# A modulation stage merged into the projection stage behind it, context's rows without their unread columns, and scan masks of 64 columns

## The chip, the cores and the metric

The kernel runs on one core of a Trainium2 chip. The metric is the device time of one execution in microseconds (us). A core has TensorE (PE: matrix products), VectorE (DVE), ScalarE (ACT), GpSimd (POOL) and SyncE (SP), which here only issues transfers. PEld is TensorE's loading of the stationary operand.

## What is computed

One layer over 2048 latent tokens with 256 context tokens ahead of them. The modulation is a row of 6 x 1024 numbers for each of two condition vectors; the projections of the modulated, normalised tokens feed two kinds of recurrent scans; then come a readout and a mixture of experts.

```python
mod = silu(c) @ w_mod + b_mod                 # latent tokens: sh1, sc1, g1, sh2, sc2, g2
modc = silu(c_ctx) @ w_mod + b_mod            # context: only csh1, csc1 are used
h = layer_norm(x) * (1.0 + sc1) + sh1
hc = layer_norm(ctx) * (1.0 + csc1) + csh1
p, pc = h @ w_in, hc @ w_in                   # 2560 HGRN2 columns (q, i, zf, zb, g), 1728 RWKV columns
# RWKV columns: r, k, v (512 each), two decay and one "a" low rank (32 each), gate low rank (96)
# context only starts the scans: o_c and y_c, the scans' outputs over context, are dropped
o_c, s_c = hgrn2_chunk_scan(q_c, k_c, v_c, f_c, 0);  o_l, _ = hgrn2_chunk_scan(q_l, k_l, v_l, f_l, s_c)
y_c, st_c = rwkv7_scan(*sin_c, 0);                   y_l, _ = rwkv7_scan(*sin_l, st_c)
out = concat([hgrn2_readout(o_l, g_l), rwkv7_readout(y_l, r, k, v, g)]) @ w_out
```

For context the state needs k, v and the decays, so that its q, g and r columns and its RWKV gate are read by nothing that reaches the output.

## The kernel before

The program is a row of stages, each with its own tiles and semaphores, with a barrier of all engines between them: modulation, RWKV projection, HGRN projection with preparation, scans, readout, experts, combine. The change touches the first four.

**Modulation** (L124 to L229). SP loads c and c_ctx, the lower bound's logits, `w_mod` in three blocks of 8 MiB (eight transfers each), the bias rows, then stores zero pads and spare rows. TensorE multiplies each block into an accumulator of its own; VectorE adds the bias, and SP stores 2 x 6144 numbers as `S["mod"]`.

**RWKV projection** (L541 to L760). `S["mod"]`'s shift and scale are read back as columns. Tokens come in nine groups of 256; group 0 is context. For each group VectorE forms the statistics and normalises (`norm`; POOL makes the reciprocal roots), TensorE turns the tile (`turn`), ScalarE and VectorE modulate halves of it into `hT`, and TensorE makes 14 outputs of 8 products each (`products`), which VectorE and ScalarE copy out in turns (`outputs`). POOL stores `hT` and the outputs (`stores`). TensorE's written order is turn 0, turn 1, products 0, turn 2, products 1, turn 3, and so on; VectorE's is norm and modulation of group g + 1, then the copies of group g. SP also loads `w_hg`, the HGRN columns of `w_in`, here.

**HGRN projection and preparation** (L863 to L1300). Each group has 16 slots of HGRN outputs in the order of `HG_OUTS` (four q, four z, two i, four z, two g; i and g are two slots wide). Beside them runs the preparation of the RWKV operands, two steps of 128 tokens for each group: SP loads `raw`, VectorE mixes neighbours (`shift`), ScalarE takes tanh and sigmoid, TensorE multiplies, and a chain through VectorE and ScalarE follows. The instructions of both are merged on each engine by written times, so that each engine runs them in a fixed order.

**Scans** (L1676). VectorE first forms masks (`masks`, L237): 128 x 128 masks of seven levels for two directions, masks "before" and "up to", and then the copies of 64 columns which the scans read. Then it clears the states, and both scans start.

## Time and profile before

| | us |
|---|---|
| median of 3 runs (4879.82 to 4886.01) | 4881.15 |
| the profiled execution | 4879.35 |
| its span, first to last instruction | 4877.7 |
| from the span's start to RWKV's first product | 121.7 |
| to HGRN's first product | 641.5 |
| to the scans' first product | 1469.3 |

The stages run one after the other, so that a stage that ends earlier moves all that follows. In the timeline a line gives start and duration, engine and line of code, operation, the tile written and the tiles read, shapes and count, and in brackets the engine's idle time just before with what ended it. A transfer's line is the time of its issue, not of its landing.

### The profile page before, as it was taken

Reading aid. Unit: us, or ns where it says so; the run is one execution under the profiler, and the core shown is the slowest. Engines: PE = TensorE matmul, PEld = TensorE weight load, DVE = VectorE, ACT = ScalarE, POOL = GpSimd, SP = SyncE. Lnnn points to the kernel's source line nnn. Section 1 sums busy time; section 2 is a strip of 40 time slices with the busy share of each in tenths; the row PEclk is TensorE's granted clock in tenths of the full one; section 3 lists DMA queues with packets and bytes.
Section 4 is the critical chain, followed back from the end, with each engine's and each line's share of the span. In section 5 each row is a group of like instructions: output and inputs, shape, how many; then the busy total and the mean of one; then the engine's idle time right before and its main releaser. Section 6 shows DMA issues by size and latency. Waiting matters only on the chain. (4 is left out here: it accounts for less than half of the span.)

```text
span 4877.7 us, 121761 instructions
## 1 busy us (share of the span) xinstructions
PE 4263.4 (87%) x46754; PEld 2903.1 (60%) x46754; DVE 2149.1 (44%) x3961; ACT 1193.9 (24%) x3062; POOL 1490.9 (31%) x1863
## 2 busy tenths in 40 slices
PE   2999979999987898888888885887699999998997
PEld 0777856667657888888888883444333333333333
DVE  1111146777754555555555554888311111111115
ACT  0000034444433333333343332322000000000000
POOL 0000001111113565656565563442422222221220
PEclk7999989999999999999999997988799999999999
DMA  9411145665652322232322225442776899999877
GB/s 291 176 64 55 46 150 190 201 198 195 203 160 78 96 78 89 76 98 77 98 76 80 78 76 164 137 135 88 286 301 241 358 385 388 381 391 402 336 283 293
DMA packets 320464, 914.75 MB, mean 188 GB/s; under 512 B 72336, under 2 KB 171024, under 8 KB 270640
## 3 DMA queue, kind: packets, MB, share of 16 engines
q1 hardware_dynamic: 266192, 759.98, 44.2%
q0 software_dynamic: 46944, 131.97, 7.5%
q10 hardware_dynamic: 6912, 16.78, 0.9%
q8 instruction: 319, 5.23, 0.5%
q14 instruction: 97, 0.79, 0.1%
HBM read 951.09 MB, written 209.17 MB: 238 GB/s over the span
## 5 line engine op out<-in xcount | busy, mean ns | idle before, releaser
L2525 PE MATMUL exp_gate_up<-exp_w_gate,exp_rows_and_rowsT 128*64 128x512 f32 x1664 | 741.7, 602 | 51.2 <-DMA exp_w_up<-in_moe_w_up_dram 50.1
L2525 PE MATMUL exp_gate_up<-exp_w_up,exp_rows_and_rowsT 128*64 128x512 f32 x1664 | 742.5, 603 | 0.0
L2525 PEld LDWEIGHTS exp_gate_up<-exp_w_gate,exp_rows_and_rowsT 128*64 128x64 f32 x1664 | 229.0, 139 | 536.7 <-issue 536.5
L1584 POOL TENSOR_TENSOR rw_A_level<-rw_A_rho_beta,const_level_masks 128x256 f32<-128x256 f32 x432 | 371.5, 880 | 490.4 <-DVE rw_A_rho_beta L1603 294.1
L744 PE MATMUL rwp_product<-rwp_hT,rwp_w_rw 128*128 128x256 f32 (+1 forms) x2016 | 444.7, 384 | 0.0
L744 PEld LDWEIGHTS rwp_product<-rwp_hT,rwp_w_rw 128*128 128x128 f32 (+1 forms) x2016 | 381.4, 190 | 61.5
L897 PE MATMUL hgp_product<-hgp_hT,const_w_hg 128*128 128x256 f32 x1728 | 393.7, 383 | 15.8 <-DMA hgp_hT<-s_hT 15.8
L2476 DVE TENSOR_TENSOR exp_hidden<-exp_hidden,exp_gate_up 64x512 f32<-64x512 f32 x104 | 71.9, 692 | 750.8 <-ACT exp_hidden L2457 750.8
L2550 PE MATMUL exp_down<-exp_w_down,exp_hiddenT 128*64 128x512 f32 x1664 | 380.0, 598 | 1.4
L897 PEld LDWEIGHTS hgp_product<-hgp_hT,const_w_hg 128*128 128x128 f32 x1728 | 326.5, 192 | 70.5 <-DMA hgp_hT<-s_hT 16.2
L1620 DVE TENSOR_TENSOR rw_inverse<-rw_inverse,rw_inverse_bank 128x512 f32<-128x512 f32 x288 | 197.2, 685 | 316.6 <-PE rw_inverse_bank L1494 315.4
L2457 ACT ACTIVATE exp_hidden<-exp_gate_up 64x512 f32<-64x512 f32 x104 | 61.3, 589 | 974.8 <-PE exp_gate_up L2525 974.8
L2434 POOL DMA_INDIRECT s_yb<-exp_out,exp_row_slot x104 | 103.8, 998 | 612.9 <-PE exp_rows_turned L2510 486.5
L1491 PE MATMUL rw_inverse_bank<-rw_inverse,rw_X 64*64 64x64 f32 x5760 | 236.5, 221 | 35.7 <-ACT rw_X L1544 22.4
L894 PE MATMUL hgp_product<-const_w_hg,hgp_hT 128*128 128x512 f32 x576 | 253.4, 595 | 2.0 <-DVEq L882 2.0
L2079 PE MATMUL read_projected<-read_w_out,read_mixT 128*128 128x512 f32 x512 | 237.2, 624 | 4.5 <-DVE read_w_out L1944 2.9
L1544 ACT ACTIVATE rw_X<-rw_inverse_bank 128x256 f32<-128x256 f32 x360 | 135.6, 381 | 425.2 <-PE rw_inverse_bank L1483 418.7
L1483 PE MATMUL rw_inverse_bank<-rw_inverse,rw_A_level 64*64 64x64 f32 x5760 | 216.9, 222 | 19.9 <-DVE rw_inverse L1620 11.5
L1491 PEld LDWEIGHTS rw_inverse_bank<-rw_inverse,rw_X 64*64 64x64 f32 x5760 | 200.3, 135 | 53.3 <-issue 45.0
L2550 PEld LDWEIGHTS exp_down<-exp_w_down,exp_hiddenT 128*64 128x64 f32 x1664 | 121.3, 136 | 184.9 <-issue 178.9
L2525 PEld LDWEIGHTS exp_gate_up<-exp_w_up,exp_rows_and_rowsT 128*64 128x64 f32 x1664 | 229.0, 139 | 0.0
L1494 PE MATMUL rw_inverse_bank<-rw_X,rw_inverse 64*64 64x64 f32 x4608 | 192.4, 218 | 26.2 <-issue 26.1
(401 smaller groups left out, 7711.0 us busy)
## 6 DMA issues: line engine op xcount, KB each, us to landing
exp_w_gate<-in_moe_w_gate_dram SPq DMA_DIRECT2D x208, 1024.0 KB
exp_w_up<-in_moe_w_up_dram SPq DMA_DIRECT2D x208, 1024.0 KB
exp_w_down<-in_moe_w_down_dram SPq DMA_DIRECT2D x104, 2048.0 KB
s_rw_in<-prep_operands SPq DMA_DIRECT2D x72, 514.0 KB, 4.1
rw_operands<-s_rw_in SPq DMA_DIRECT2D x72, 514.0 KB, 5.3
rw_tokens<-s_rw_tm SPq DMA_DIRECT2D x144, 192.0 KB, 6.1
hg_qkf<-s_hg_in SPq DMA_DIRECT2D x36, 768.0 KB, 7.9
mod_w<-in_w_mod_dram SPq DMA_DIRECT2D x24, 1024.0 KB, 26.1
```

The source lines that it names most:

```text
L744: mm = nc.tensor.matmul(mp[o % 2][0:width, 0:GROUP], w_in[:, k, c0 - 5 * D_HG:c0 - 5 * D_HG + width], hT[b][:, k, :], start=(k == 0), stop ...
L894: mm = nc.tensor.matmul(self.mp[o % 4][:], self.hT[b][:, k, j * P:(j + 1) * P], self.w[:, k, c0:c0 + D_HG], start=(k == 0), stop=(k == KD ...
L897: mm = nc.tensor.matmul(self.mp[o % 4][:, 0:GROUP], self.w[:, k, c0:c0 + P], self.hT[b][:, k, :], start=(k == 0), stop=(k == KD - 1))
L1483: i = nc.tensor.matmul(self.pa[d][q, 0, j, :], self.al[d][l % 2][q, j, :], self.rt[u][d][q, 1, j, :], start=True, stop=True)
L1491: i = nc.tensor.matmul(self.pa[d][q, 0, j, :], self.x[d][q, j, :], self.rt[u][d][q, 0, j, :], start=True, stop=True)
L1494: i = nc.tensor.matmul(self.pa[d][q, 1, j, :], self.rt[u][d][q, 0, j, :], self.x[d][q, j, :], start=True, stop=True)
L1544: nc.scalar.activation(self.x[d][:], self.pa[d][:, 0], ACT.Copy).then_inc(s["x_ready"], 1)
L1584: nc.gpsimd.tensor_tensor(self.al[d][l % 2][:], self.ar[u][d][:, :, 0, :], self.K["lvc"][:, d, l, :].unsqueeze(1).broadcast_to([P, NPAIR, ...
L1620: V.tensor_tensor(rt[:], rt[:], self.pa[d][:], ALU.add).then_inc(s["r_ready"], 1)
L2079: mm = self.nc.tensor.matmul(self.py[j][:], self.mT[:, k, :], self.w_out[:, k, j * 512:(j + 1) * 512], start=(k == 0), stop=(k == KD - 1))
L2525: i = nc.tensor.matmul(pgu[u][q:q + BLK], xT[:, k, r * BLK:(r + 1) * BLK], w[r][:, k, :], start=(k == 0), stop=(k == KD - 1))
L2550: i = nc.tensor.matmul(pd[u][c * 64 + x:c * 64 + x + BLK], hT[u][:, k, x:x + BLK], wd[r][:, k, c * 512:(c + 1) * 512], start=(k == 0), sto ...
```

## The change

1. The modulation is no stage any more. A class `Modulation` puts its instructions into the RWKV projection's engine programs. `w_mod` goes block by block through the tile of `w_hg`, which is loaded after the third block has been used. Block 0 (shift and scale 1) is multiplied between turn 0 and turn 1; its four rows are turned by TensorE, and VectorE adds the bias, which is loaded as columns, into `cols`. Blocks 1 and 2 are multiplied between products 0 and turn 2, and between products 1 and turn 3; VectorE adds their bias before it normalises the next group, and POOL stores them later.
2. For context's group four of 14 RWKV outputs (r) and the gate output, and four q and two g outputs of the HGRN projection, are left out, with their copies; q and g are set to zero. The preparation clears those parts of `raw` and loads the rest.
3. The masks are formed on the 64 columns that are read; the 128-column ones are gone.

```diff
+    def load_w(self, sp, b):
+        if b > 0:
+            sp.wait_ge(self.s["part_done"], b)
+        for k in range(KD):
+            sp.dma_start(self.w[:, k, :], self.A["w_mod"][0, k * P:(k + 1) * P, b * 2 * D:(b + 1) * 2 * D]).then_inc(self.got[k // 2], 16)
+    def load_rest(self, sp):
...
+        for r in range(2):
+            sp.dma_start(self.bias[:, r].rearrange("p j k -> p (j k)"), A["b_mod"][0, 0:2 * D].rearrange("(c p) -> p c", p=P)).then_inc(s["bias_loaded"], 16)
+        for d in range(2):
+            for l in range(2):
+                sp.dma_start(self.lbl[:, d, l, :], A["hg_lb_logits"][d, l].rearrange("(h p) -> p h", p=P)).then_inc(s["lb_loaded"], 16)
...
+    def store(self, pool):
...
+        pool.wait_ge(s["rows_added"], 8)
+        for j in range(4):
+            pool.dma_start(self.places(self.S["mod"])[j][:, 1:3], self.row[32 * j:32 * j + 2]).then_inc(s["rows_stored"], 16)
...
+    def dve_start(self, dve):
...
+        dve.wait_ge(s["sigmoid_done"], 1)
+        nc.vector.tensor_tensor(self.cs[:].rearrange("p k r -> p r k"), self.cols[:], self.sg[:], ALU.mult).then_inc(s["silu_done"], 1)
+        dve.wait_ge(s["lb_loaded"], 64)
...
+        dve.wait_ge(s["lb_exp_done"], 1)
...
+    def dve_copy(self, dve):
...
+        dve.wait_ge(s["part_done"], 1)
...
+        for j in (0, 2):
+            q = slice(32 * j, 32 * j + 2)
+            nc.vector.tensor_copy(self.first[q, :], self.acc[q, :]).then_inc(s["part_copied"], 1)
...
+    def dve_columns(self, dve, cols, ready):
...
+        dve.wait_ge(s["part_turned"], 1)
+        dve.wait_ge(s["bias_loaded"], 32)
...
+        for r in range(2):
+            for j in range(2):
+                i = nc.vector.scalar_tensor_tensor(halves(cols, r, j), by_row[:, 1 - r, 2 * j:2 * j + 2], float(j), halves(self.bias, r, j), ALU.add, ALU.add)
+        i.then_inc(ready, 1)
+    def dve_rows(self, dve, b):
...
+        dve.wait_ge(s["part_done"], b + 1)
+        for j in range(4):
+            q = slice(32 * j, 32 * j + 2)
+            nc.vector.tensor_tensor(self.row[q, b - 1, :], self.acc[q, :], self.row[q, b - 1, :], ALU.add).then_inc(s["rows_added"], 1)
+    def pe(self, pe, b):
...
+        for k in range(KD):
+            if k % 2 == 0:
+                pe.wait_ge(self.got[k // 2], 32 * (b + 1))
+            for j in range(4):
+                mm = nc.tensor.matmul(self.acc[32 * j:32 * j + 2, :], self.cs[:, k, :], self.w[:, k, j * 512:(j + 1) * 512],
+                                      start=(k == 0), stop=(k == KD - 1))
...
 def masks(nc, m, K):
...
+        for h in range(2):
+            q = slice(h * RW_C, (h + 1) * RW_C)
+            o.link(nc.vector.tensor_tensor(xi[q, :], si[q, q], ti[q, q], ALU.bitwise_xor))
+            nc.vector.tensor_tensor(order[q, 0, :], tf[q, q], sf[q, q], ALU.is_gt)
+            nc.vector.tensor_tensor(order[q, 1, :], sf[q, q], tf[q, q], ALU.is_gt)
...
-        for l in range(7):
-            o.link(nc.vector.tensor_tensor(xf[:], ge[:, l, :], ge[:, l + 1, :], ALU.subtract))
-            for d in range(2):
-                o.link(nc.vector.tensor_tensor(K["lvl"][:, d, l, :], xf[:], order[:, d, :], ALU.mult))
+        o.link(nc.vector.tensor_tensor(only[:], ge[:, 0:6, :], ge[:, 1:7, :], ALU.subtract))
+        for d in range(2):
+            o.link(nc.vector.tensor_tensor(K["lvc"][:, d], only[:], order[:, d, :].unsqueeze(1).broadcast_to([P, 6, RW_C]), ALU.mult))
...
+        dead = lambda g, o: isinstance(g, int) and g == 0 and (o < 4 or o == NO - 1)
...
+                mod.load_c(sp)
                 load_x(0, 0)
+                mod.load_w(sp, 0)
+                mod.load_rest(sp)
...
                 load_x(2, 0)
+                mod.load_w(sp, 1)
+                mod.pads(sp)
+                mod.load_w(sp, 2)
+                load_x(3, 1)
+                load_x(4, 0)
+                sp.wait_ge(mod.s["part_done"], 3)
                 for k in range(KD):
                     sp.dma_start(K["w_hg"][:, k, :], A["w_in"][0, k * P:(k + 1) * P, 0:5 * D_HG]).then_inc(s["hg_w_loaded"], 16)
...
+                mod.store(pool)
                 stores(NG - 2, 1)
                 stores(NG - 1, 0)
...
                 def ahead(g, b, half, row):
...
                     norm(g, b)
...
+                    if isinstance(g, int) and g == 0:
+                        mod.dve_copy(dve)
+                        mod.dve_columns(dve, cols, s["cols_ready"])
+                        dve.wait_ge(s["cols_ready"], 1)
                     turn(g, b, half, row)
...
+                mod.dve_start(dve)
                 ahead(0, 0, 0, 0)
                 ahead(1, 1, 0, 1)
                 outputs(0, 0, 0)
+                mod.dve_rows(dve, 1)
                 ahead(2, 0, 1, 1)
                 outputs(1, 1, 0)
+                mod.dve_rows(dve, 2)
...
                 turn(0, 0)
+                mod.pe(pe, 0)
+                mod.pe_turn(pe)
                 turn(1, 1)
                 products(0, 0)
+                mod.pe(pe, 1)
                 turn(2, 0)
                 products(1, 1)
+                mod.pe(pe, 2)
...
+def unused(g, kind):
+    return isinstance(g, int) and g == 0 and kind in "qg"
...
-STAGES = [modulation, rw_projection, hg_projection_and_prep, scans, readout, experts, combine]
+STAGES = [rw_projection, hg_projection_and_prep, scans, readout, experts, combine]
```

The pads, the spare rows and the remaining bias rows are issued in `pads`, between blocks 1 and 2. The logits' exponential on ScalarE and the products that follow it on VectorE are otherwise the same instructions as before.

## Rows read from the trace of the kernel before

**Rows 1.** The page's first part: TensorE's busy time, share and instructions.

```profile
PE 4263.4 (87%) x46754; PEld 2903.1 (60%) x46754; DVE 2149.1 (44%) x3961; ACT 1193.9 (24%) x3062; POOL 1490.9 (31%) x1863
```

**Rows 2.** Busy time in stretches: length, engines, granted clock, DMA share, GB/s.

```profile
6.00:9.00 3.00, 0.00 (x0) 0.00 (x0) 1.20 (x8) 1.72 (x3) 0.00 (x0) 1.00 0.78 303
...
12.00:15.00 3.00, 0.00 (x0) 0.00 (x0) 0.00 (x0) 0.00 (x0) 0.00 (x0) 1.00 1.01 426
...
69.00:90.00 21.00, 8.44 (x64) 1.54 (x56) 7.79 (x12) 0.00 (x0) 0.00 (x0) 0.74 1.55 17
```

**Rows 3.** Timeline, 0 to 100 us: start, duration, instruction, idle before and releaser.

```profile
2.08 2.22 SPq L154 DMA_DIRECT2D mod_lb_logits<-in_hg_lb_logits_dram  x4
...
27.55 8.97 PE L226 MATMUL mod_acc<-mod_w,mod_c_silu 128*2 128x512 f32 x64 [27.55 <-DMA mod_w<-in_w_mod_dram]
...
35.06 0.10 PEld L226 LDWEIGHTS mod_acc<-mod_w,mod_c_silu 128*2 128x2 f32 x4 [0.33 <-issue]
...
42.43 7.48 SPq L160 DMA_DIRECT2D mod_row<-in_b_mod_dram  x8
...
68.55 5.71 DVE L216 TENSOR_TENSOR mod_row<-mod_acc,mod_row 2x512 f32<-2x512 f32 x8 [60.04 <-DMA mod_row<-in_b_mod_dram]
...
77.52 2.84 DVE L216 TENSOR_TENSOR mod_row<-mod_acc,mod_row 2x512 f32<-2x512 f32 x4 [3.26 <-PE mod_acc L226]
...
94.76 2.45 SPq L572 DMA_DIRECT2D rwp_mod_cols<-s_mod  x4
...
99.08 0.17 DVE L701 TENSOR_SCALAR rwp_mod_cols<-rwp_mod_cols 128x16 f32<-128x16 f32 x1 [18.72 <-DMA rwp_mod_cols<-s_mod]
```

**Rows 4.** Timeline, 100 to 172 us: the first groups of the RWKV projection.

```profile
102.71 0.69 DVE L668 BATCH_NORM_STATS2 rwp_stats<-rwp_x 128x6 f32<-128x512 f32 x1 [3.46 <-DMA rwp_x<-in_ctx_dram]
...
107.26 3.26 PE L730 MATMUL rwp_turned<-const_ident,rwp_x 128*128 128x128 f32 x16 [29.82 <-DVE rwp_x L678]
...
108.45 2.91 ACT L639 ACTIVATE rwp_hT<-rwp_turned,rwp_mod_cols 128x128 f32<-128x128 f32 x8 [100.65 <-PE rwp_turned L730]
...
118.19 3.67 PE L730 MATMUL rwp_turned<-const_ident,rwp_x 128*128 128x128 f32 x16 [7.68 <-DVE rwp_x L678]
...
121.66 49.49 PE L744 MATMUL rwp_product<-rwp_hT,rwp_w_rw 128*128 128x256 f32 x224
```

**Rows 5.** Timeline, 171 to 180 us: the gap between two groups.

```profile
171.88 1.77 POOL L614 DMA_DIRECT2D s_rw_ctx<-rwp_rw_out  x2 [53.71 <-ACT rwp_rw_out L648]
...
175.74 3.67 PE L730 MATMUL rwp_turned<-const_ident,rwp_x 128*128 128x128 f32 x16 [4.60 <-DVE rwp_x L678]
```

**Rows 6.** Timeline, 645 to 750 us: second projection stage, context's group.

```profile
650.77 2.03 DVE L1159 TENSOR_TENSOR prep_mixed<-prep_raw 128x1792 f32<-128x1792 f32 x1 [28.10 <-DMA prep_raw<-s_rw_ctx]
...
665.41 5.77 PE L897 MATMUL hgp_product<-hgp_hT,const_w_hg 128*128 128x256 f32 x16
...
722.69 2.03 DVE L1166 TENSOR_TENSOR prep_mixed<-prep_raw 128x1792 f32<-128x1792 f32 x1 [0.25 <-DVEq L1239]
...
730.96 13.90 PE L894 MATMUL hgp_product<-const_w_hg,hgp_hT 128*128 128x512 f32 x32
...
736.03 2.02 DVE L1176 TENSOR_TENSOR prep_mixed<-prep_mixed,prep_raw 128x1792 f32<-128x1792 f32 x1 [0.24 <-DVE prep_bonus L1243]
...
748.24 1.37 PE L1112 MATMUL prep_bank<-prep_tanh_w,prep_low_rank_w 32*128 32x128 f32 x13
```

**Rows 7.** Timeline, 1453 to 1470 us: masks at the start of the scans.

```profile
1453.72 0.23 DVE L255 CAST mask_s_float<-mask_s_index 128x128 f32<-128x128 int32 x1 [0.48 <-POOL mask_expert_index L249]
...
1463.85 0.62 DVE L275 TENSOR_TENSOR const_level_masks<-mask_xor_float,mask_s_before_t 128x128 f32<-128x128 f32 x2
...
1468.43 0.06 DVE L289 MEMSET const_chunk_starts<- 128x4 f32 x1
...
1468.53 0.72 ACT L365 ACTIVATE hg_logf<-hg_qkf,const_eps 128x512 f32<-128x512 f32 x1 [0.64 <-DMA hg_v<-s_hg_v]
...
1469.31 1.97 PE L1462 MATMUL rw_inverse_bank<-rw_operands 64*64 64x64 f32 x32 [27.76 <-DVE const_spare L1384]
```

More of the change, by code:

```diff
@@ L239, in masks @@
     si, ti = m.sb("s_index", [P, P], I32), m.sb("t_index", [P, P], I32)
-    xi = m.sb("xor", [P, P], I32)
-    sf, tf, xf = m.sb("s_float", [P, P]), m.sb("t_float", [P, P]), m.sb("xor_float", [P, P])
-    ge = m.sb("xor_at_least", [P, 8, P])
-    order = m.sb("s_before_t", [P, 2, P])
+    xi = m.sb("xor", [P, RW_C], I32)
+    sf, tf, xf = m.sb("s_float", [P, P]), m.sb("t_float", [P, P]), m.sb("xor_float", [P, RW_C])
+    ge, only = m.sb("xor_at_least", [P, 7, RW_C]), m.sb("xor_level", [P, 6, RW_C])
+    order = m.sb("s_before_t", [P, 2, RW_C])
     bi = m.sb("expert_index", [P, N_EXP], I32)
@@ L267, in on_dve @@
         nc.vector.memset(K["weight"][:], 0.0)
[L268 to L286 removed]
+        nc.vector.memset(K["one"][:], 1.0)
+        o.link(nc.vector.memset(K["first"][:], 1.0))
         nc.vector.memset(K["first"][:, 0, :, 0:1], 0.0)
@@ L569, in _ @@
             def _(sp):
-                for r, (src, c0) in enumerate(((1, 0), (0, 0))):
-                    for j in range(2):
-                        sp.dma_start(cols[:, r, j, :], S["mod"][src, (c0 + j) * D:(c0 + j + 1) * D].rearrange("(k p) -> p k", p=P)).then_inc(s["cols_loaded"], 16)
                 def load_x(g, b):
@@ L593, in _ @@
                 sp.wait_ge(s["hg_w_loaded"], 16 * KD)
+                sp.wait_ge(mod.s["pads_stored"], 16 * 5)
             @block.gpsimd
@@ L610, in stores @@
                     ctx_group = isinstance(g, int) and g == 0
-                    for lo, hi, rows in ((0, 12, P), (12, 14, GATE_LORA)):
+                    for lo, hi, rows in ((4, 12, P), (12, 13, GATE_LORA)) if ctx_group else ((0, 12, P), (12, 14, GATE_LORA)):
                         dst = S["rw_ctx"] if ctx_group else S["rw_lat"]
@@ L898, in pe @@
                                           start=(k == 0), stop=(k == KD - 1))
-            mm.then_inc(s["product_done"], 1)
+            mm.then_inc(s["product_done"], 3 if (kind, j) == ("z", 7) and unused(g, "g") else 1)
 def by_pair(t):
@@ L973, in load @@
         sp.sem_inc(self.K["turns"], 1)
-        for lo, hi, rows in ((0, 12, P), (12, 14, GATE_LORA)):
-            if isinstance(q, int) and q < 2:
+        ctx = isinstance(q, int) and q < 2
+        for lo, hi, rows in ((4, 12, P), (12, 13, GATE_LORA)) if ctx else ((0, 12, P), (12, 14, GATE_LORA)):
+            if ctx:
                 dst, src = self.raw[0:rows, lo:hi, 0:P + 2], self.S["rw_ctx"][lo:hi, 0:rows, q * P:q * P + P + 2]
@@ L1017, in pool_start @@
         o = Order(pool, s["order_pool"])
-        o.link(nc.gpsimd.memset(self.raw[GATE_LORA:, 12:14, :], 0.0))
+        o.link(nc.gpsimd.memset(self.raw[:, 0:4, :], 0.0))
+        o.link(nc.gpsimd.memset(self.raw[:, 13, :], 0.0))
+        o.link(nc.gpsimd.memset(self.raw[GATE_LORA:, 12, :], 0.0))
         o.link(nc.gpsimd.memset(self.mu[GATE_LORA:, 12:14], 0.0))
```

276 lines of the change are left out of this document (148 added, 128 removed).

## The prediction, made before the change was run

> **What bounds the kernel now.** I read the page first: TensorE is busy 87% of the span [rows 1], so only time in which TensorE stands, or work taken from TensorE itself, can be won. Then I read the timelines of the three stretches which the change touches, each for what TensorE waits for. In the first 107 us it is hardly used: three bursts of modulation products behind three 8 MiB blocks of weights, then the two halves of the modulation's end (rows stored, read back) and context's load [rows 2, 3, 4]. From 121.66 us on it runs the RWKV products; between two groups it waits 4.6 us for the next group's normalisation [rows 4, 5]. In the second projection stage TensorE and the chain of the preparation (VectorE and ScalarE) nearly keep pace with each other [rows 6]. At the start of the scans TensorE waits for VectorE alone, which forms masks [rows 7].
>
> The sum is made against the profiled execution: 4879.35 us, a span of 4877.7 and 1.65 around it. The median of the runs shown, 4881.15, is 1.8 above it.
>
> **Part 1, the start, worked out in order of time.** The new order of SP's queue is: c and c_ctx, context's two tiles, modulation block 0, the bias as columns, the four logit vectors, then w_in.
>
> Block 0's weights: today the first product starts at 27.55 [rows 3]. Leaving out the logits saves 2.2 us of issue [rows 3], the two context tiles put 1.05 MB ahead, 2.5 us at the 426 GB/s of the streaming [rows 2]: about 27.8.
>
> The trap is the logits. VectorE's new `dve_start` waits for them before it normalises anything, TensorE's first instructions are context's transposes, which want the normalised tile, and only then come block 0's products. So when do the logits land? Today the bias rows are issued from 42.43 on behind the third block, and VectorE, for which the first sum was ready at 36.5 (27.55 + 8.97), gets them only at 68.55 [rows 3], when 24 MiB have passed (59 us at 426 GB/s). A load queued behind weights on SP lands after them. The Trainium skill, "DMA: Bandwidth & Descriptors", section "Queues, rings and completion order", says that on each DMA engine descriptors are consumed in ring order; the trace agrees with 68.55. The same section warns that completion is not first in, first out when a later transfer runs on fewer engines; by that the logits could be early, which is the first rival below.
>
> Behind block 0 lie two bias loads of 2048 four-byte elements and four of 512: 6144 elements. The nearest price: four loads of 1024 elements each, issued from 94.76, released VectorE at 99.08 [rows 3], 4.3 us with the first latency in it; pure issue was 2.45, 0.6 us per 1024, so 3.7 us for 6144 is the lower end. The upper end is the stretch from 69 to 90 us, in which the queue moved 17 GB/s [rows 2]: the pads and spare rows, by their shapes some 15,600 pieces of 4 to 256 bytes, took these 21 us, so 8.3 us for 6144. I take 4.5: logits at 32.3.
>
> Then, step by step: eight small VectorE operations, 1.2 us in sum [rows 2], and ScalarE's exponential, 1.6 with the hand-overs: 33.9. Context's normalisation to the first transpose, 4.55 (102.71 to 107.26) [rows 4]: 38.5. Sixteen transposes, 3.3: 41.8. Block 0's products took 8.97 [rows 3], part of them at half clock; 64 matmuls in 16 passes of 0.43 each [rows 3] are 6.9 at the full clock and 13.8 at half. Here they follow the transposes without a pause, so 7.5: 49.3. Two copies of 2x512 (0.71 each, a quarter of the four additions' 2.84 [rows 3]), 1.5; four transposes 1.0; four tiny column sums 0.8: 52.6. Context's modulation, 2.9 on ScalarE [rows 4] and about 2.6 on VectorE: 55.5. VectorE then normalises group 1, 4.5: 59.8, and from its transposes to the first product are 3.5 us (118.19 to 121.66) [rows 4]: 63.3. All of w_in (7.1 MB, 17 us) has landed by about 52.
>
> Context's RWKV products: 14 outputs took 49.49 [rows 4], 3.5 each, the first a little more because the clock has just risen. Five of the later ones go, 17.3 us, and 32.2 remain: they end at 95.5 instead of 171.15. Gain so far 75.6.
>
> **Part 2, what the merge gives back.** Blocks 1 and 2 of the modulation are now multiplied between groups. Today the gap from the last product to the next transpose is 4.60 us [rows 5]. After: 6.9 for 64 matmuls at the full clock, 0.1 to hand over, four additions 2.84 on VectorE [rows 3], and only then the normalisation, 4.55, because VectorE holds it in program order behind the additions: 14.4. That is 9.8 more, twice: 19.6 given back. Their weights cost nothing: block 1 is issued when block 0 is multiplied (49) and lands near 73, needed at 95; block 2 is issued at about 102 and lands near 125, needed at 164. The cover is 22 and 39 us; beyond it each microsecond counts fully. The pads and the spare rows, 21 us of the queue today, lie between the two and use the same cover. w_hg (10.5 MB, 25 us) now starts near 170 and is wanted at 641 less the gain.
>
> The four stores of the rows move to POOL's queue, between the stores of one group and the reciprocal root of a later group that TensorE waits for. Two stores of large tiles took 1.77 there [rows 5]; four take 3.5 at that price, and nothing if the group's own waits cover them. These are small, two rows each, so I take 2.3, once. Net gain of the first stage: 75.6 - 19.6 - 2.3 = 53.7.
>
> **Part 3, the second projection stage.** Four q outputs and two g outputs of context go from TensorE. The first q lies in a wait for the first preparation and frees nothing. The second (5.77) stands right ahead of the preparation's norm product [rows 6]: the whole chain behind it moves up by 5.8. The third and fourth (7.0) then only open a wait, because the chain through VectorE and ScalarE paces the transposes behind them. The two g, 13.9 us [rows 6], stand ahead of the next group: TensorE would come to the third preparation at 748.24 - 5.8 - 13.9 = 728.5. But that preparation's shift ran on VectorE from 722.69 to 738.05 [rows 6] almost without a pause; 5.8 earlier it ends at 732.2, and with the tanh 732.6. So 15.6 passes on. Bounds: 5.8 if the g's find no taker, 19.8 if all of it does. The first preparation waits for `raw` at 650.77 [rows 6]; nine tiles in place of fourteen are 0.3 MB less: 0.9 more. Together 16.5. POOL's longer clearing of `raw` (about 1 us more, done near 641) is covered by that same wait.
>
> **Part 4, the masks.** From 1453.72 to 1468.43 VectorE makes masks, then clears the state, and TensorE's first product follows at 1469.31 [rows 7]. After the change the pairs of 128-column level masks, 0.62 each [rows 7], go, seven of them, with their differences and copies; what is left is some 30 operations, most on 64 columns, 6.9 us by the same rows (estimates from the 128-column price: an unlinked one 0.13, a linked one 0.24, the three on 384 columns 0.6, the 1024-column clear 0.9). VectorE is done 7.9 us sooner. The HGRN sums, which VectorE takes up 5 us after the first products, then come up against the logarithms, the second of which ScalarE only starts at 1468.53 when its load lands [rows 7], and wait about 1 us. I take 6.8; lower end 3 (operands late), upper end 8.
>
> **Sum.** 53.7 + 16.5 + 6.8 = 77.0 us; 4879.35 - 77 = 4802.4. With the median a little above the profile: 4803 us.
>
> **Rivals.**
> 1. The logits land early. Then context is normalised and transposed before block 0, whose last quarter of products ends 3.4 us after 27.8; copies, columns and modulation bring 37.3; group 1's tile (behind the first half of w_in) lands near 39, its products start at 47. The end of group 0 moves from 95.5 to 79: 4787. Against it: 68.55 [rows 3].
> 2. The second projection stage does not pass its gain on: the chain, not TensorE, sets its pace from the first preparation on, and only a few us remain of 16.5: 4818. For it: the third and fourth q find no taker even in my working; against it: TensorE had no pause at 748.24 itself.
> 3. The small-element loads run at the slow end and block 0's products wholly at 1.2 GHz: 3.8 + 6.2 more, with the masks at their lower end 3.8: 4817. With rival 2 on top, 4832.
> 4. Slower than before: block 2 is late. SP stands in the issue of the pads and spare rows before it may issue block 2, and TensorE waits for it before group 3 with everything behind it. Each us beyond 164 counts; it takes a landing at 241 in place of 125 to cancel the 77 us. The 21 us that the pads take now speak against it.
>
> TensorE's waits at two gaps grow from 4.60 to 7.5 us of standing still. That adds nothing through the clock: the sixteen transposes took 3.67 after a wait of 7.68 and 3.67 after one of 4.60 [rows 4, 5].
>
> **Chances and range.** The sum as worked out 0.64 (its own range 4793 to 4814), early logits 0.09 (4787), stage two keeps its gain 0.12 (4818), slow loads and clock 0.10 (4817 to 4832), slower 0.03, no change 0.02. Range for 8 in 10: 4786 to 4823. This kernel's measurement tells apart about 0.2%, 10 us: faster 0.95, same 0.02, slower 0.03.
>
> **What would show it.** In the profile after: VectorE's first normalisation waits for the logits until about 32 and runs before block 0's products, which start near 42 (rival 1: normalisation before 10); context's products end near 95; two gaps of about 14 us around blocks 1 and 2; the third preparation's product 15 us closer to the first; the scans' first product about 9 us after their masks begin instead of 15.6. I am wrong if SP's queue serves the logits early, or if stage two's length shrinks by less than 10.

## The result, and the profile after

The changed kernel takes 4847.6 us (median of 6 runs, 4832.1 to 4852.9), the kernel before on the same chip 4880.5 (6 runs, 4866.9 to 4886.0): ratio 0.9928, 95% interval 0.9907 to 0.9949. It is faster by some 33 us. The prediction said 77, 4803 us, with a range up to 4823: too much, and the time lies outside. The profiled execution took 4846.38 us, its span is 4844.8.

First the start, as in [rows 3 to 5]: the timeline of the changed kernel.

```profile
7.39 19.82 SPq L165 DMA_DIRECT2D rwp_mod_bias<-in_b_mod_dram  x2
27.25 3.69 SPq L168 DMA_DIRECT2D rwp_lb_logits<-in_hg_lb_logits_dram  x4
33.72 0.17 DVE L227 TENSOR_TENSOR rwp_lb_max<-rwp_lb_logits 128x8 f32<-128x8 f32 x1 [28.68 <-DMA rwp_lb_logits<-in_hg_lb_logits_dram]
...
39.71 3.41 PE L805 MATMUL rwp_turned<-const_ident,rwp_x 128*128 128x128 f32 x16 [39.71 <-DVE rwp_x L746]
43.05 7.05 PE L277 MATMUL rwp_mod_acc<-const_w_hg,rwp_c_silu 128*2 128x512 f32 x64
...
63.72 31.32 PE L823 MATMUL rwp_product<-rwp_hT,rwp_w_rw 128*128 128x256 f32 x144 [0.33 <-DVEq L766]
...
94.97 7.05 PE L277 MATMUL rwp_mod_acc<-const_w_hg,rwp_c_silu 128*2 128x512 f32 x64
...
102.60 2.84 DVE L263 TENSOR_TENSOR rwp_mod_row<-rwp_mod_acc,rwp_mod_row 2x512 f32<-2x512 f32 x4 [7.10 <-PE rwp_mod_acc L277]
109.93 3.68 PE L805 MATMUL rwp_turned<-const_ident,rwp_x 128*128 128x128 f32 x16 [7.91 <-DVE rwp_x L746]
...
176.99 3.65 PE L805 MATMUL rwp_turned<-const_ident,rwp_x 128*128 128x128 f32 x16 [7.59 <-DVE rwp_x L746]
...
465.15 2.21 POOL L203 DMA_DIRECT2D s_mod<-rwp_mod_row  x4
...
469.64 3.48 PE L805 MATMUL rwp_turned<-const_ident,rwp_x 128*128 128x128 f32 x16 [7.28 <-DVE rwp_x L746]
```

Each step of parts 1 and 2 can be read off: the logits at 33.7 (forecast 32.3), context's transposes at 39.7 (38.5), block 0's products at 43.05 for 7.05 (41.8, 7.5), the first RWKV product at 63.7 (63.3), the end of context's products at 95.0 (95.5). Behind blocks 1 and 2 TensorE waits 7.91 and 7.59 us for the normalisation; at 469.64, behind the stores on GpSimd's queue (465.15), 7.28 in place of the 5.08 us of the same gap before, 2.2 us for which 2.3 had been set. That gap in the kernel before:

```profile
524.38 3.64 PE L730 MATMUL rwp_turned<-const_ident,rwp_x 128*128 128x128 f32 x16 [5.08 <-DVE rwp_x L678]
```

Then the second projection stage, as in [rows 6]: first TensorE's products for the first and the second preparation in the kernel before, then TensorE and VectorE in the changed kernel.

```profile
659.53 2.42 PE L1112 MATMUL prep_bank<-prep_tanh_w,prep_low_rank_w 32*128 32x128 f32 x13 [12.18 <-ACT prep_tanh_w L1040]
...
702.97 1.37 PE L1112 MATMUL prep_bank<-prep_tanh_w,prep_low_rank_w 32*128 32x128 f32 x13
```

```profile
602.97 2.42 PE L1218 MATMUL prep_bank<-prep_tanh_w,prep_low_rank_w 32*128 32x128 f32 x13 [33.15 <-ACT prep_tanh_w L1146]
...
641.14 1.37 PE L1218 MATMUL prep_bank<-prep_tanh_w,prep_low_rank_w 32*128 32x128 f32 x13
...
677.25 5.58 PE L1000 MATMUL hgp_product<-hgp_hT,const_w_hg 128*128 128x256 f32 x16 [7.96 <-DVEq L981]
682.75 1.37 PE L1218 MATMUL prep_bank<-prep_tanh_w,prep_low_rank_w 32*128 32x128 f32 x13
...
857.87 5.40 PE L1000 MATMUL hgp_product<-hgp_hT,const_w_hg 128*128 128x256 f32 x16 [2.32 <-DVEq L981]
```

```profile
674.19 2.03 DVE L1282 TENSOR_TENSOR prep_mixed<-prep_mixed,prep_raw 128x1792 f32<-128x1792 f32 x1 [0.25 <-DVE prep_bonus L1349]
676.36 0.35 DVE L960 TENSOR_SCALAR hgp_k_out<-hgp_sig,const_one_minus_lb 128x256 f32<-128x256 f32 x1
676.63 0.41 DVE L961 TENSOR_SCALAR hgp_f_out<-hgp_sig,const_one_minus_lb,const_lb 128x256 f32<-128x256 f32 x1
```

The second preparation comes 5.3 us closer to the first (5.8 forecast), the third 8.9 (15.6 forecast). VectorE's shift ended 5.3 us earlier against the first preparation, near the 5.8 forecast; but TensorE had still to multiply context's last z output, and its bank was freed only at 677.04, behind the last piece of the shift. It waited 7.96 us, and the product then took 5.58 at the lower clock.

The masks, as in [rows 7]: TensorE waits 20.20 us ahead of its first product of the scans, 27.76 before, so 7.6 us less for a forecast of 6.8.

```profile
1410.31 1.97 PE L1568 MATMUL rw_inverse_bank<-rw_operands 64*64 64x64 f32 x32 [20.20 <-DVE const_spare L1490]
```

So far the steps hold, but the gain does not last. Start of the same instruction in both traces (in parentheses the forecast gain):

| Point | before | after | gain |
|---|---|---|---|
| last RWKV product | 625.3 | 569.4 | 55.9 (53.7) |
| third preparation | 748.24 | 682.75 | 65.5 (70.2) |
| last product of the second stage | 1441.0 | 1389.5 | 51.5 (70.2) |
| first product of the scans | 1469.31 | 1410.31 | 59.0 (77.0) |
| last product with the state in the scans' chains | 2951.4 | 2914.6 | 36.8 (77) |
| last product with the experts' up weights | 4747.5 | 4714.4 | 33.1 (77) |

Fourteen microseconds go behind the third preparation, 22 in the scans, where the change touches nothing that TensorE computes (and 3.7 behind them, which no run here explains). The stretches show where to look: length, busy time of PE, PEld, DVE, ACT and POOL, granted clock, DMA share and GB/s; first before, then after.

```profile
2000.00:2200.00 200.00, 178.23 (x4503) 165.30 (x4502) 109.18 (x191) 77.33 (x202) 118.02 (x136) 1.00 0.29 88
2200.00:2400.00 200.00, 176.17 (x4554) 162.95 (x4556) 110.55 (x194) 74.78 (x200) 123.56 (x148) 1.00 0.29 82
```

```profile
2000.00:2200.00 200.00, 178.51 (x4549) 165.62 (x4550) 103.76 (x185) 71.14 (x191) 114.12 (x140) 0.97 0.27 78
2200.00:2400.00 200.00, 173.72 (x4132) 160.00 (x4129) 100.09 (x181) 68.30 (x177) 104.40 (x126) 0.96 0.29 89
```

TensorE is as busy as before, but its granted clock is 0.96 to 0.97, where it was 1.00. The waits of TensorE in that part of the scans (waiting line, releaser: us in total, times, longest) name the place; before, then after.

```profile
PE rw_inverse_bank L1460 <- issue: 15.7, 6, 3.0
```

```profile
PE rw_inverse_bank L1566 <- issue: 47.6, 20, 4.8
```

L1460 and L1566 are the same line, the first in the body of the scans' loop; "issue" is a wait for which the profile shows no releaser. Of the 47.6 us, 31.5 stand at the six jumps of the loop, the other 16.1 in the middle of its body, where the same line runs again. The head of the loop, where the hardware has just jumped back, in both timelines:

```profile
2093.87 1.06 PE L478 MATMUL hg_state_psum<-hg_v,hg_k_tokens 128*128 128x128 f32 x8
2097.24 1.96 PE L1460 MATMUL rw_inverse_bank<-rw_operands 64*64 64x128 f32 x32 [2.31 <-issue]
```

```profile
2033.04 1.06 PE L530 MATMUL hg_state_psum<-hg_v,hg_k_tokens 128*128 128x128 f32 x8
2038.39 1.08 PE L1566 MATMUL rw_inverse_bank<-rw_operands 64*64 64x128 f32 x7 [4.30 <-issue]
2041.42 2.93 PE L1566 MATMUL rw_inverse_bank<-rw_operands 64*64 64x128 f32 x25 [1.95 <-issue]
```

One wait of 2.31 us before; after, 4.30 us, seven matmuls, 1.95 us, and the other 25 matmuls at half the clock. Over the six jumps of the loop it is 2.3 to 3.0 us before; after, 1.6 to 4.8 and then 1.7 to 2.4 more. What could TensorE wait for there? The profiles' lists of DMA queues (packets, MB, share) hold one for instructions; before, then after:

```profile
q8 instruction: 319, 5.23, 0.5%
```

```profile
q8 instruction: 342, 5.60, 0.5%
```

5.60 MB in 342 packets is 16 KB each. When one of them has landed, TensorE goes on: at the 12 jumps of the two kernels its first product starts 1.7 to 1.9 us after the end of a fetch, and in the changed kernel's scans all 34 other waits of over 1 us without a releaser, 56.5 us in sum, end 1.2 to 2.0 us after one, though fetches start only every 4.8 us (median). So these are waits for code.

The Trainium skill, "Runtime: NRT & Kernel Launch", section "Instruction fetch mechanics", says that instructions are refilled in blocks of 16 KiB, 256 instructions, and that a taken branch to a target which is not held forces a fetch before the engine can go on; the packets and the wait at the loop's head agree. The same section of the Trainium skill calls the crossing of a block's end mostly hidden; here 28 of the 34 waits, 44 us in sum, stand behind a fetch away from the jumps, and the measurement decides.

The change takes 172 traced matmuls (344 instructions with their weight loads) from TensorE's program ahead of the scans' loop. Modulo 256 that moves all later code by 88 instructions (with the waits and drains that the trace records it is 342, so 86). **Theory A**: the loops lose by where their code now lies in the fetched pieces. **Rival B**: the clock falls by the moment at which a pause happens to come, or by the tiles' new addresses in SBUF; the code has no part in it.

### The profile page after: what moved, and what is told of

It is laid out like the page before. It is cut to its first block and busy times, and to the rows that moved or that the text cites. A ratio compares the mean times of both kernels' runs of the same rounds, so it can differ in the third digit from the quotient of the medians.

```text
span 4844.8 us, 121360 instructions
## 1 busy us (share of the span) xinstructions
PE 4251.3 (88%) x46582; PEld 2901.3 (60%) x46582; DVE 2133.4 (44%) x3931; ACT 1190.9 (25%) x3055; POOL 1490.3 (31%) x1870
## 5 line engine op out<-in xcount | busy, mean ns | idle before, releaser
L823 PE MATMUL rwp_product<-rwp_hT,rwp_w_rw 128*128 128x256 f32 (+1 forms) x1936 | 424.4, 382 | 0.3 <-DVEq L766 0.3
L823 PEld LDWEIGHTS rwp_product<-rwp_hT,rwp_w_rw 128*128 128x128 f32 (+1 forms) x1936 | 364.2, 189 | 58.9 <-issue 0.7
L1000 PE MATMUL hgp_product<-hgp_hT,const_w_hg 128*128 128x256 f32 x1664 | 382.7, 385 | 14.1 <-DVEq L981 11.0
L1000 PEld LDWEIGHTS hgp_product<-hgp_hT,const_w_hg 128*128 128x128 f32 x1664 | 316.0, 193 | 67.6 <-issue 14.0
L997 PE MATMUL hgp_product<-const_w_hg,hgp_hT 128*128 128x512 f32 x544 | 240.7, 598 | 1.9 <-DVEq L981 1.9
L1589 PEld LDWEIGHTS rw_inverse_bank<-rw_inverse,rw_A_level 64*64 64x64 f32 x5760 | 194.7, 136 | 27.6 <-issue 18.0
```

Of the source, the lines that this page charges most:

```text
L823: mm = nc.tensor.matmul(mp[o % 2][0:width, 0:GROUP], w_in[:, k, c0 - 5 * D_HG:c0 - 5 * D_HG + width], hT[b][:, k, :], start=(k == 0), stop ...
L997: mm = nc.tensor.matmul(self.mp[o % 4][:], self.hT[b][:, k, j * P:(j + 1) * P], self.w[:, k, c0:c0 + D_HG], start=(k == 0), stop=(k == KD ...
L1000: mm = nc.tensor.matmul(self.mp[o % 4][:, 0:GROUP], self.w[:, k, c0:c0 + P], self.hT[b][:, k, :], start=(k == 0), stop=(k == KD - 1))
L1589: i = nc.tensor.matmul(self.pa[d][q, 0, j, :], self.al[d][l % 2][q, j, :], self.rt[u][d][q, 1, j, :], start=True, stop=True)
```

## The experiments

Times are medians of 4 runs (10 for the masks alone), ratios are to the kernel before in the same session (4877.3, 4874.5 and 4872.0 us in three sessions); such a ratio is not that of the two medians and differs from it by up to 0.002.

**The code moved, forth and back.** To the changed kernel instructions are added in TensorE's first idle time; each waits for a semaphore that is up already, and the build puts two such waits into one instruction:

```diff
                 pe.wait_ge(mod.s["ident_ready"], 1)
+                for _ in range(176):
+                    pe.wait_ge(mod.s["ident_ready"], 1)
```

> The changed kernel with 88 more instructions on TensorE (waits on a semaphore that is already up), all in its first idle time, so that its later code lies where the code of before lies, counted modulo 256 instructions (16 KB, the size of the pieces in which the trace shows instructions being fetched). Theory A (the loss in the second projection stage and in the scans comes from where the loops' first instructions fall in those pieces: after the jump back TensorE runs a few instructions and waits for the next piece, and its clock falls): the waits without a releaser at the head of the scans' loop go from 4.3 + 1.9 us to about 2.5 once, an iteration of the scans takes about 170 us in place of 175.7, the clock falls in the scans a few times in place of 23, and the time is 20 to 35 us below the changed kernel's 4847.6: 4812 to 4828. Rival B (the clock falls by the moment at which a pause happens to come, or by where the tiles lie in SBUF): 4832 to 4853, as before this edit, and the iteration stays at 175 us.

Measured: 4803.1 us (4793.3 to 4813.1), ratio 0.9842, interval 0.9826 to 0.9859, lower still than theory A's 4812 to 4828. An iteration of the scans takes 170.0 us, where the changed kernel's takes 175.5 and that of before 169.9. The loop's head is that of before, one wait and no second:

```profile
2029.88 1.06 PE L530 MATMUL hg_state_psum<-hg_v,hg_k_tokens 128*128 128x128 f32 x8
2033.12 3.13 PE L1568 MATMUL rw_inverse_bank<-rw_operands 64*64 64x128 f32 x32 [2.18 <-issue]
```

and the granted clock comes back, in the same stretches, to 0.98 and 0.99 (1.00 before); it falls 14 times in the scans, 20 times in the changed kernel, where theory A expected a few:

```profile
2000.00:2200.00 200.00, 179.29 (x4494) 165.84 (x4490) 105.55 (x190) 70.17 (x187) 111.16 (x136) 0.99 0.31 94
2200.00:2400.00 200.00, 176.75 (x4568) 164.96 (x4570) 108.62 (x188) 77.73 (x204) 121.60 (x142) 0.98 0.25 73
```

The same 336 waits (168 instructions) in the modulation of the kernel before put its code where the changed kernel's lies:

```diff
                 pe.wait_ge(silu_sem, 1)
+                for _ in range(336):
+                    pe.wait_ge(silu_sem, 1)
```

> The kernel before with 168 more instructions on TensorE in its first idle time, so that its later code lies where the changed kernel's lies, modulo 256 instructions; nothing else. Theory A (code position): it becomes slower by 20 to 40 us, 4900 to 4920, an iteration of the scans takes about 175 us in place of 169.8, and waits of over 3.5 us stand at the head of the scans' loop. Rival B (moments of the pauses, SBUF addresses): 4880 within 10 us and the iteration stays at 170.

Measured: 4906.6 us (4897.6 to 4914.7), ratio 1.0067, 1.0050 to 1.0084. It waits 3.8 to 4.5 us at five of six heads and 1.6 to 2.4 more behind 8 matmuls; one head:

```profile
2101.89 1.12 PE L1462 MATMUL rw_inverse_bank<-rw_operands 64*64 64x128 f32 x8 [4.38 <-issue]
2104.92 2.83 PE L1462 MATMUL rw_inverse_bank<-rw_operands 64*64 64x128 f32 x24 [1.91 <-issue]
```

Its profiled run, the fastest of the four, lost 10.4 us in the second stage but only 4.3 in the scans, less than expected (an iteration takes 173.5 us, 175 expected). The packets of the instruction queue follow the place in both directions, 318 for the changed kernel with its code moved back and 344 for the kernel before moved:

```profile
q8 instruction: 318, 5.21, 0.5%
q8 instruction: 344, 5.64, 0.5%
```

Both directions together decide for A: nothing but TensorE's code moved. B keeps the spread between runs of one kernel.

**The masks alone**, in the kernel before; TensorE's code is untouched.

```diff
-        nc.vector.tensor_scalar(ge[:, l, :], xf[:], float(1 << l), None, ALU.is_ge)
...
+        o.link(nc.vector.tensor_scalar(ge[:, l, :], xf[:], float(1 << l), None, ALU.is_ge))
```

> The kernel before with the changed masks alone; TensorE's code is untouched. If the masks are worth what the sum says, the first product of the scans comes 6.8 us closer to the end of the second projection stage, and the time is 4873; theory A expects iterations of 170 us as in the kernel before, since the code has not moved. A rival by which the smaller masks themselves (their place in SBUF, the operand of GpSimd's multiplications) slow the scans expects iterations of about 175 us and a time of 4890 to 4905.

Measured: 4869.2 us (4859.0 to 4879.6, 10 runs) against 4877.3; ratio 0.9993, 0.9981 to 1.0006, which does not tell it from no change. The profile does: TensorE's wait ahead of the scans is 20.20 us, as in the changed kernel.

```profile
1465.34 1.12 PE L1456 MATMUL rw_inverse_bank<-rw_operands 64*64 64x64 f32 x16 [20.20 <-DVE const_spare L1378]
```

The scans last as long as before (1484 us), so the smaller masks do not slow them. But the clock falls 13 times in them, 6 times in the kernel before, and the second stage took 5.3 us longer, both with the same TensorE code at the same place: so much differs between two executions.

**The logits first.**

```diff
                 load_x(0, 0)
+                mod.load_logits(sp)
                 mod.load_w(sp, 0)
```

> The changed kernel with the four logit vectors issued ahead of the weights of block 0 instead of behind them; TensorE's code is untouched. If VectorE's wait for the logits at the start (to 33.7 us) sets the chain, context is normalised and turned while the weights still come, block 0's products end near 36 us, the first RWKV product comes near 50 in place of 63.7, and the time falls by 10 to 15 us: 4833 to 4838. By theory A the scans lose the same 5 to 6 us an iteration as in the changed kernel (the code has not moved), although everything comes 13 us earlier; by rival B the number of falls of the clock changes with the moments, and with it the time by up to 30 us either way.

Measured: 4822.9 us (4815.4 to 4843.7), ratio 0.9904, 0.9878 to 0.9930. The timeline:

```profile
8.77 0.17 DVE L230 TENSOR_TENSOR rwp_lb_max<-rwp_lb_logits 128x8 f32<-128x8 f32 x1 [3.90 <-DMA rwp_lb_logits<-in_hg_lb_logits_dram]
...
36.15 0.39 DVE L256 SCALAR_TENSOR_TENSOR rwp_mod_cols<-rwp_mod_turned,rwp_mod_bias 128x8 f32<-128x8 f32 x4 [1.21 <-PE rwp_mod_turned L288]
...
43.71 0.69 DVE L740 BATCH_NORM_STATS2 rwp_stats<-rwp_x 128x6 f32<-128x512 f32 x1 [4.50 <-DMA rwp_x<-in_x_dram]
...
48.17 3.67 PE L809 MATMUL rwp_turned<-const_ident,rwp_x 128*128 128x128 f32 x16 [12.05 <-DVE rwp_x L750]
52.18 31.55 PE L827 MATMUL rwp_product<-rwp_hT,rwp_w_rw 128*128 128x256 f32 x144 [0.33 <-DVEq L770]
```

The logits come 25 us earlier, the first RWKV product 11.5: then group 1's tile, queued behind block 0 and half of w_in, is what is late (VectorE has it at 43.71, TensorE waits 12.05 us). Rival 1 had put that product at 47. The double wait at the loops' heads stays, as A says. The medians fall by 25 us, more than the 11.5 of the start; with a spread of 28 us that rest is not explained (in the profiled run, the fastest of the four, the scans are 11 us shorter than in the changed kernel's).

**Both.**

> The changed kernel with both edits: the logit vectors ahead of block 0's weights, and 88 more instructions on TensorE in its first idle time. If the two add up (the logits brought the end of the RWKV products 10.5 us closer, the code's place 44 us in the medians), the time is 10.5 below the 4803.1 of the kernel with the code's place alone: 4792, within the spread of that one (4783 to 4803). By theory A the iteration of the scans is 170 us and one wait of 2 to 3 us stands at the head of their loop. Rival: the better time of the kernel with the logits first (4822.9) came in part from the moments at which the clock falls, which the moved code replaces; then nothing is added beyond the 10.5, or less.

Measured: 4803.0 us (4800.2 to 4805.6), ratio 0.9856, 0.9835 to 0.9877. Of the 10.5 us of the start 9.2 are in the trace (last RWKV product at 557.9, 567.1 with the code's place alone), but the scans lasted 6.5 us longer than in the kernel with the code's place alone, and the medians are equal. The rival holds.

**Other places**, by the same edit.

> The changed kernel with 24 more instructions on TensorE in its first idle time. In the changed kernel 7 weight loads and 7 matmuls of the scans' loop run after the jump back before TensorE waits a second time, so that with the waits and register instructions between them about 20 instructions are left in that piece; 24 more put the loop's first instruction at the start of a piece. Theory A: one wait at the head, no second one; the iteration of the scans at about 170 us, the time 4800 to 4825. Rival B (the place does not matter, any shift gave what the kernel with 88 gave by chance): no order by place; then 4790 to 4850 without the second wait having gone.

Measured: 4828.8 us (4821.6 to 4837.4), ratio 0.9903, 0.9879 to 0.9927. The second wait is gone, as expected, but the first is 3.2 us or more at four of six heads, and the time lies just above the 4800 to 4825 expected: the place of the loop's first instruction is not all.

```profile
2037.69 3.31 PE L1568 MATMUL rw_inverse_bank<-rw_operands 64*64 64x128 f32 x32 [3.60 <-issue]
```

> The changed kernel with 216 more instructions on TensorE in its first idle time: the first instruction of the scans' loop then stands about 60 instructions ahead of the end of a piece, where it is about 20 in the changed kernel and 190 in the kernel before. Theory A: the second wait is still there, shorter by the time of the 40 instructions more that run meanwhile (0.7 us at 17 ns each, 256 in the 4.5 us between two fetches), so about 1 us in place of 1.7 to 1.95; the clock falls less often, the time is between the two others: 4815 to 4840. If the second wait is as long as in the changed kernel, or gone, the reading of the pieces is wrong.

Measured: 4821.0 us (4816.8 to 4836.9), ratio 0.9901, 0.9873 to 0.9929. One head shows 2.18 us, 27 matmuls and 0.84 us, as expected; the next one 4.44 us and no second wait. At the other four the second wait is 0.5 to 1.7 us.

The records of the instruction queue explain the long first wait. Fetches around one jump, start to end, and TensorE's first product behind it (us):

```
kernel           fetches                                            first product
before           2091.0-2092.1  2094.1-2095.3  2097.6-2098.9        2097.24
changed          2033.8-2035.0  2034.4-2036.6  2038.7-2040.0        2038.39
changed + 88     2027.1-2028.2  2030.3-2031.3  2033.4-2034.8        2033.12
changed + 24     2033.1-2034.4  2033.8-2035.9  2038.0-2039.1        2037.69
```

A fetch takes 1.1 us (median of some 280 in the scans). In each row TensorE starts 1.8 to 1.9 us after the second fetch has ended; at all 84 heads of the 14 kernels it is 1.7 to 2.5 us. Where the second fetch starts within 1 us of the first (19 heads), it takes 1.8 to 2.4, and TensorE stands 2.2 to 4.8 us, median 4.0; where they are 2.9 us or more apart (60 heads), 1.8 to 4.4, median 2.4. By its place the first is the piece that follows the end of the loop and the second the target of the jump: so the place of the jump counts too. The records do not name the pieces; this reading is inferred.

**Context's order in the second stage** (code at 88).

```diff
+    if isinstance(g, int) and g == 0:
+        kind, j, _ = HG_OUTS[o]
+        if kind == "q" or (kind == "z" and j < 4):
+            return 0.001 * o
+        return 0.20 + 0.98 * sum(2 if HG_OUTS[i][0] == "i" else 1 for i in range(8, o) if HG_OUTS[i][0] != "g") / 16
```

> The changed kernel with its code moved by 88 as above, and in the second projection stage context's group of the HGRN products stands in another order: its first four z outputs ahead of the first preparation's products, and those behind them correspondingly earlier on TensorE, ScalarE and VectorE; nothing is left out. If the third preparation came only 9.6 us closer, where 16.5 were forecast, because TensorE waits 7.96 us for VectorE, which frees the product banks only behind the pieces of its shift, that wait goes, and the four products (14 us) run in the 33 us in which TensorE stands ahead of the first preparation: the third preparation comes 6 to 14 us earlier against the first, and the time is 4803.1 less that: 4789 to 4797. Rival: the third preparation is set by the end of VectorE's shift (676.2 us) and tanh alone; then at most 6 us are won, and where context's outputs only push VectorE's shift back, nothing: 4797 to 4805.

Measured: 4801.3 us (4797.9 to 4803.5), ratio 0.9849, 0.9829 to 0.9870: no gain.

```profile
584.96 16.80 PE L1007 MATMUL hgp_product<-hgp_hT,const_w_hg 128*128 128x256 f32 x64 [16.86 <-DMA hgp_hT<-s_hT]
...
665.12 5.62 PE L1007 MATMUL hgp_product<-hgp_hT,const_w_hg 128*128 128x256 f32 x16
678.62 2.42 PE L1225 MATMUL prep_bank<-prep_tanh_w,prep_low_rank_w 32*128 32x128 f32 x13 [7.88 <-ACT prep_tanh_w L1153]
```

The four products now run ahead of the first preparation (601.68), and the last z is out of the way; the third preparation comes 2.9 us closer (76.9 us behind the first, 79.8 in the changed kernel), and TensorE waits 7.88 us for the tanh, whose operand VectorE's shift gives. The rival (at most 6 us are won) holds: VectorE's chain sets that preparation.

**Context's columns kept**, code at the place of before; `dead` and `unused` return False, and all rows are stored and loaded.

```diff
-        dead = lambda g, o: isinstance(g, int) and g == 0 and (o < 4 or o == NO - 1)
+        dead = lambda g, o: False
```

> The changed kernel with all of context's columns kept: the RWKV projection multiplies, stores and loads all fourteen of context's outputs again, the second projection stage all sixteen; the merged modulation and the masks stay. 252 more instructions on TensorE in its first idle time hold the later loops at the places of the kernel before. Against the changed kernel at these places (4803.1) it should lose the five RWKV outputs, 17.3 us, and what the second stage gained. If that is the 9.6 us by which the trace shows the third preparation closer, the time is 4830; if the 16.5 of the prediction, 4837; the spread of these kernels is 8 us either way.

Measured: 4839.9 us (4834.7 to 4842.6), ratio 0.9923, 0.9901 to 0.9945. Against the same place with columns left out, its last RWKV product comes 19.1 us later, the end of the second stage 26.2, of the scans 25, of the experts 29; the two profiled runs differ by 29.5, the medians by 36.8. So the two projections gave some 26 us, where 17.3 + 16.5 = 33.8 had been forecast: 19.1 in the first, only 7.1 in the second. The rest of the medians' difference, some 3 us behind the second stage and 7 between executions, is open.

**All together, at three places.** Logits first, context's order, and 88, 120 and 152 instructions.

> The logits first, context's order in the second projection stage and 88 more instructions on TensorE together. If the parts add up in the profile (10.5 at the start, 2.2 in the second stage), the time is 12 below 4803: 4788 to 4796. If what comes earlier is taken back by falls of the clock in the scans, as where the logits came first with the same 88 (4803.0), it stays at 4795 to 4803.

> The same with 120 instructions in place of 88. Theory A: between the places 88 (no second wait) and 216 (waits of 2 and 0.8, or 4.4, at the head of the scans' loop); the jump back now stands 32 instructions further on in its piece. If the wait for the jump's target grows where the piece behind the loop is fetched shortly before it, the scans take between 1485 and 1500 us by this place, and the time is 4785 to 4810; a time above 4815 speaks for a second dependence.

> The same with 152 instructions. As for 120: the scans between 1485 and 1500 us, the time 4785 to 4810. Of the three places the one with the fewest falls of TensorE's clock in the scans is expected to be the fastest, whatever the total of the waits; rival: the total of TensorE's waits for code orders them.

Measured: 4795.6 us (ratio 0.9840, 0.9814 to 0.9866), 4810.5 (0.9862, 0.9838 to 0.9887) and 4799.2 (0.9836, 0.9808 to 0.9865). The first and the last are the fastest kernels here, but not told apart from the changed kernel at 88 (0.9842), nor does 4795.6 decide between the sum of the parts (4788 to 4796) and its rival (4795 to 4803). The medians of the three follow the falls of the clock in the scans (12, 21 and 18), as expected, though the first and the last are not told apart; the rival fails, for the least total of waits without a releaser (88 us at 120) has the longest time. The fewest falls did not give the shortest scans (1479 us at 152): waits and clock both count, as the last table shows. It gives, from each profiled run, the scans from first to last product, TensorE's waits of over 0.15 us behind the first product, and the work lost to the clock (half of the time at 1.2 GHz, by the granted clock).

| Kernel | place | scans | waits | clock | rest |
|---|---|---|---|---|---|
| before | 88 | 1484 | 172 | 13 | 1299 |
| masks alone | 88 | 1484 | 162 | 24 | 1297 |
| before + 168 | 0 | 1489 | 154 | 36 | 1299 |
| changed | 0 | 1507 | 163 | 48 | 1296 |
| logits first | 0 | 1496 | 162 | 42 | 1292 |
| changed + 24 | 24 | 1513 | 176 | 42 | 1296 |
| changed + 88 | 88 | 1488 | 164 | 26 | 1297 |
| both | 88 | 1494 | 167 | 35 | 1292 |
| context's order | 88 | 1487 | 165 | 25 | 1297 |
| columns kept | 88 | 1486 | 161 | 29 | 1296 |
| changed + 216 | 216 | 1494 | 164 | 30 | 1300 |
| all, 88 | 88 | 1485 | 163 | 27 | 1294 |
| all, 120 | 120 | 1499 | 166 | 42 | 1291 |
| all, 152 | 152 | 1479 | 151 | 35 | 1293 |

The rest is the same work in all, 1291 to 1300 us; the scans are that, plus the waits, plus what the clock takes. At one place the clock still takes 13 to 35 us (place 88), so that the place sets it only in part.

## Why the prediction was wrong

**The step that failed is the sum**: 53.7 + 16.5 + 6.8 was taken from the whole time, as if every stage that the change leaves alone kept its length. No row and no rival spoke of TensorE's code, which the change shortens by 344 instructions. At the place of the old code the changed kernel takes 4803.1 us, 74 below the 4877.3 of its session (by the ratio of 0.9842 it would be 77). So some 44 of the 77 us went to the moved code by the medians, 33 by the two profiled runs; the two other pairs at the places 0 and 88 differ by 29 us (the kernel before) and 20 (the logits first).

In the scans that is the clock: TensorE's waits are as long in sum at both places (163 and 164 us), but the clock takes 48 us in place of 26. Around the six jumps of the loop it stands at 1.2 GHz for 41 us, with the code moved back for 14, which makes 14 of the 22 us; the rest lies at other waits. In the changed kernel it falls at each of the six jumps, before at two. Over all kernels it fell at all 18 heads with double waits at place 0, and at 27 of the 42 heads at place 88 with their single wait.

The place explains the second stage as well: at its loop's head the changed kernel waits 2.32 us (857.87) and 3.1 (1038.39), the kernel before moved there 1.99 and 1.88, and at 24, 88 and 216 no such wait stands; from its first preparation to its last product the changed kernel's stage lasts 786.5 us at place 0 and 776.2 to 776.4 at the three others. The two waits are 5.4 of these 10 us, the clock takes 5 more.

**Part 1** was right to 0.6 us at the end of context's products (rival 1 fell), in part by luck: the logits came 1.4 us late, and what followed made up for it. The rule of ring order that the prediction took from the Trainium skill ("DMA: Bandwidth & Descriptors", section "Queues, rings and completion order") agrees with the trace: the last of block 0 landed at 27.8, the logits from 31.1 to 33.7. The trace does not need the rule, though: SP stood in the issue of the bias columns until 27.21 (the line at 7.39) and issued the logits only then.

**Part 2** gave back what was forecast: the gaps around blocks 1 and 2 last 15.0 and 14.6 us for 14.4, and the gain at the last RWKV product is 55.9 us for 53.7.

**Part 3**, the second projection stage, is the term that was mis-sized: 15.6 at the third preparation measured 8.9. The prediction counted the tanh as the last condition and let the g products' 13.9 us pass on; the last z product was still queued, for a bank that VectorE frees behind its shift. Rival 2 was right in its mechanism, and only for this part. At the stage's end still less is left: against the kernel with its columns kept, 7.1 us of the 16.5. The prediction had named as a sign of being wrong that the stage shrinks by less than 10: between the last products of the two stages it grew by 4.4 us, and shrank by 5.7 with the code moved back.

**Part 4** gave 7.6 for 6.8. The sentence that longer gaps add nothing through the clock was right for the gaps it spoke of (the sixteen transposes took 3.68 us behind 7.91 of waiting, 3.67 behind 4.60 before); the short waits elsewhere did it. Rivals 3 and 4 did not come.

That the kernel at 88 takes 4803.1, the very forecast, is luck in part: in its profiled run (4813.1) the RWKV projection gave 58.2 us for 53.7, the second stage 5.7 for 16.5, the masks 7.6 for 6.8, in sum 71.5 at the first product of the scans, 5.5 short of 77.

## What to carry to other kernels

An edit that changes the number of instructions on the engine that sets the time moves all its later code, and loops in other stages can gain or lose as much as the edit itself (here 4803 to 4848 us for one program). Before judging such an edit, compare the waits without a releaser at the first line of each loop, and measure it with the code moved by some idle instructions at a few places. And where an engine's waits look no longer than before, look at the granted clock: here the waits in the scans were as long in sum, and 22 us went through the clock.

## What the runs showed of the hardware

At the jumps back in the scans TensorE stood 1.6 to 4.8 us (84 jumps in 14 kernels), and its first product always started 1.7 to 2.5 us after a fetch of 16 KB of instructions had ended. At place 0 it stood 1.4 to 2.4 us more behind the first 7 or 8 matmuls. Away from the jumps it waited too: 28 waits of over 1 us without a releaser in the changed kernel's scans, each ending 1.2 to 2.0 us after a fetch. Waits of the same length act differently on the clock: behind the waits of 1.0 to 1.4 us for the tanh in the second stage the granted clock fell in 3 of 8 cases before, and in 6 of 8 after. Runs of one kernel differ by up to 28 us (4815.4 to 4843.7 with the logits first, at mean granted clocks of 0.942 to 0.949); the mean clock was 0.945 to 0.948 in the six runs of the changed kernel, 0.951 and 0.952 in the four with its code at 88.
